# A two-layer streaming encoder: the 1/rms of the FFN norms moved behind the up projection, modulation units moved into the norm before the input projection

## What was changed

In the four FFNs the norm no longer makes x * rstd * scale + shift before the projection. `h_hi` and `h_lo` become head and tail of x * scale alone (`scale_head` on ACT, `scale_tail` on DVE), and the shift of both groups goes into two further columns of `h` (`shift_columns`), so up matmuls have 322 columns instead of 320. After an up step DVE multiplies both halves by `rstd` out of PSUM and copies the two columns out; ACT adds the shift's product as a bias within silu, for each group apart, and DVE adds it to `b` within the product. A block of x is scaled as soon as its `update` is done, so the first up step follows the last step of the stage before, and `sum_squares` stands ahead of that step's last block. Its operands get buffers apart from the mix (`mix_hi_b`, `mix_lo_b` in place of `h_hi`, `h_lo` in the output projection).

The input projection keeps its norm, in fewer steps: DVE makes x * scale * rstd, ACT adds the shift as a bias into the head, DVE makes the tail. Three pairs of modulation units are taken out of the first FFN's steps and stand at its end, two ahead of `sum_squares` and one behind it; their `select` follows in the first input step. `stay_busy` remains at the start of the program only. The lambda and rotary preparation moves into up steps 3 to 9, lambda's last part into a down step.

```diff
+TOKS = TOK + 2
+LAST_PAIRS = 3
...
+late = LAST_PAIRS if f == 0 else 0
+steps = {b: 2 + i * (24 if late else 26) // max(len(pairs) - late, 20) for i, b in enumerate(pairs[:len(pairs) - late])}
+steps.update({b: UP + DOWN for b in pairs[len(pairs) - late:]})
+return steps
...
-        for b in pairs_at(l, f, i):
+        late = pairs_at(l, f, UP + DOWN)
+        for b in pairs_at(l, f, i) + ([late[i - UP - DOWN + 3]] if late and i >= UP + DOWN - 3 else []):
             load_unit(2 * b)
...
-def sum_squares(n):
-    pe.wait_ge(sq_used, n + KB - 2)
-    pe.matmul(ps[:, 6, 0:TOK], ones[:], std[:], start=True, stop=False)
-    for kb in (KB - 2, KB - 1):
+def sum_squares(n, tail):
+    pe.wait_ge(sq_used, n + KB - tail)
+    mm = pe.matmul(ps[:, 6, 0:TOK], ones[:], std[:], start=True, stop=(tail == 0))
+    for kb in range(KB - tail, KB):
         pe.wait_ge(sq_ready, n + kb + 1)
-        pe.matmul(ps[:, 6, 0:TOK], ones[:], t_buf[:, kb % 2, :], start=False, stop=(kb == KB - 1))\
+        mm = pe.matmul(ps[:, 6, 0:TOK], ones[:], t_buf[:, kb % 2, :], start=False, stop=(kb == KB - 1))\
             .then_inc(sq_used, 1)
+    if not tail:
+        mm.then_inc(sum_done, 1)
...
-        return three(ps[:, 2 * u + hf, 0:TOK], w_hi[u][:, o:o + P], w_lo[u][:, o:o + P],
+        return three(ps[:, 2 * u + hf, 0:TOKS], w_hi[u][:, o:o + P], w_lo[u][:, o:o + P],
...
-def first_up_steps(l, s):
...
-        pe.wait_ge(hh_ready, n)
-        for u, hf in ((1, 0), (0, 0), (0, 1)):
...
-        pe.wait_ge(hl_ready, n)
...
+def first_up_step(l, s, n, sq0):
+    u = s % 2
+    banks(l, s, 0)
+    half_ready(l, s, 0, 0)
+    pe.wait_ge(shift_ready, n // 3 * 2 + (n % 3) // 2 + 1)
     for k in range(KB):
+        if k == KB - 1 and sq0:
+            sum_squares(sq0, 0)
+        pe.wait_ge(hh_ready, n * KB + k + 1)
+        for hf in range(2):
+            o, out = hf * W_STD + k * P, ps[:, 2 * u + hf, 0:TOKS]
+            pe.matmul(out, w_hi[u][:, o:o + P], h_hi[:, k, :], start=(k == 0), stop=False)
+            pe.matmul(out, w_lo[u][:, o:o + P], h_hi[:, k, :], start=False, stop=False)
+        pe.wait_ge(hl_ready, n * KB + k + 1)
+        for hf in range(2):
+            o, out = hf * W_STD + k * P, ps[:, 2 * u + hf, 0:TOKS]
+            mm = pe.matmul(out, w_hi[u][:, o:o + P], h_lo[:, k, :], start=False, stop=(k == KB - 1))
...
-    sq0 = KB + l * 3 * KB + (0 if f == 0 else 2 * KB)
-    first_up_steps(l, s0)
+    first_up_step(l, s0, l * 3 + 2 * f, (l * 3 + 2 * f) * KB)
+    up_step(l, s0 + 1, 0)
     for i in range(2, UP):
         up_step(l, s0 + i, 0, lambda: ada_between(l, f, i))
     for m in range(KB):
         down_step(l, s0 + UP + m, 0, f, m == 0, lambda: ada_between(l, f, UP + m))
-    wait_apart(pe, mod_taken, FFN_GROUPS[l, f][-1] + 1)
-    if f == 0 or l < DEPTH - 1:
-        sum_squares(sq0)
-        stay_busy()
+    if f == 0:
+        late = pairs_at(l, f, UP + DOWN)
+        for b in late[:2]:
+            ada_pair(b)
+        sum_squares((l * 3 + 1) * KB, 2)
+        ada_pair(late[2])
...
+    if n == 1:
+        wait_apart(pe, mod_taken, FFN_GROUPS[l, 0][-1] + 1)
...
-                None)
+                (lambda: select(FFN_GROUPS[l, 0][-1])) if i == 0 else None)
...
-    sum_squares(KB + l * 3 * KB + KB)
-    stay_busy()
...
+def norm_heads(l):
+    std_of(l * 3 + 1)
+    copy_rows(FFN_GROUPS[l, 0][-1])
     for kb in range(KB):
-        act.wait_ge(hf_ready, (l * 3 + i) * KB + kb + 1)
-        act.activation(h_hi[:, kb, :], f_buf[:, kb % 2, :], ACT.Copy).then_inc(hh_ready, 1)
+        act.wait_ge(hf_ready, l * KB + kb + 1)
+        for g, (a, b) in enumerate(GROUPS):
+            last = act.activation(h_hi[:, kb, a:b], f_buf[:, kb % 2, a:b], ACT.Identity,
+                                  bias=mod_col(g, 1, 0, kb))
+        last.then_inc(hh_ready, 1)
+def scale_head(n, kb):
+    act.wait_ge(x_ready, n * KB + kb + 1)
+    for g, (a, b) in enumerate(GROUPS):
+        last = act.activation(h_hi[:, kb, a:b], x[:, kb, a:b], ACT.Identity,
+                              scale=mod_col(g, n % 3, 1, kb))
+    last.then_inc(hh_ready, 1)
...
-    act.activation(t_buf[:, s % 2, :], ps[:, 2 * (s % 2), 0:TOK], ACT.Silu).then_inc(silu_ready, 1)
+    act.wait_ge(a_ready, n + 1)
+    for g, (a, b) in enumerate(GROUPS):
+        last = act.activation(t_buf[:, s % 2, a:b], t_buf[:, s % 2, a:b], ACT.Silu,
+                              bias=shift_w[:, s % 2, 0, g:g + 1])
+    last.then_inc(silu_ready, 1)
...
+def tail_blocks(l, f, m):
+    if f == 1 and l < DEPTH - 1:
+        scale_head(l * 3 + 3, m)
+    if f == 0 or l < DEPTH - 1:
+        square_down(l, f, m)
...
+        if m == DOWN - 1:
+            tail_blocks(l, f, m)
...
+        if m < DOWN - 1:
+            tail_blocks(l, f, m)
...
-        split(l, S_OUT + i + 2)
+        if i < OUT - 1:
+            split(l, S_OUT + i + 2)
         for m in (2 * i, 2 * i + 1):
...
-            act.wait_ge(x_ready, n + 1)
+            scale_head(l * 3 + 2, m)
...
-    norm_heads(l, 2)
+    split(l, S_OUT + OUT + 1)
+    std_of(l * 3 + 2)
...
+def norm(l):
+    rstd_of(l * 3 + 1)
+    def scaled(kb):
+        for g, (a, b) in enumerate(GROUPS):
+            last = dve.scalar_tensor_tensor(f_buf[:, kb % 2, a:b], x[:, kb, a:b], mod_col(g, 1, 1, kb),
+                                            rstd[:, a:b], ALU.mult, ALU.mult)
+        last.then_inc(hf_ready, 1)
+    scaled(0)
     for kb in range(KB):
+        if kb + 1 < KB:
+            scaled(kb + 1)
+        dve.wait_ge(hh_ready, (l * 3 + 1) * KB + kb + 1)
+        for g, (a, b) in enumerate(GROUPS):
+            last = dve.scalar_tensor_tensor(h_lo[:, kb, a:b], f_buf[:, kb % 2, a:b], mod_col(g, 1, 0, kb),
+                                            h_hi[:, kb, a:b], ALU.add, ALU.subtract)
+        last.then_inc(hl_ready, 1)
+        if kb == 2:
             split(l, S_IN + 1)
...
+def scale_tail(n, kb):
+    dve.wait_ge(hh_ready, n * KB + kb + 1)
+    for g, (a, b) in enumerate(GROUPS):
+        last = dve.scalar_tensor_tensor(h_lo[:, kb, a:b], x[:, kb, a:b], mod_col(g, n % 3, 1, kb),
+                                        h_hi[:, kb, a:b], ALU.mult, ALU.subtract)
+    last.then_inc(hl_ready, 1)
+def shift_columns(n):
+    m = n % 3 * 3 * KB
+    shift = mod[:, :, m:m + KB].rearrange("p g k -> p k g")
+    dve.tensor_copy(h_hi[:, :, TOK:TOKS], shift)
+    dve.drain()
+    dve.tensor_tensor(h_lo[:, :, TOK:TOKS], shift, h_hi[:, :, TOK:TOKS], ALU.subtract).then_inc(shift_ready, 1)
 def gate_up(l, s, j, f, i):
-    n = l * 2 * FB + f * FB + i + 2 * j
+    u, n = s % 2, l * 2 * FB + f * FB + i
+    nn = l * (STEPS // 2) + s // 2
+    dve.wait_ge(step_done, 2 * nn + u + 3)
+    dve.wait_ge(g_ready, n + 1)
+    dve.tensor_copy(shift_w[:, u], ps[:, 2 * u:2 * u + 2, TOK:TOKS])
+    dve.tensor_tensor(t_buf[:, u, :], ps[:, 2 * u, 0:TOK], rstd[:], ALU.mult).then_inc(a_ready, 1)
+    dve.tensor_tensor(f_buf[:, u, :], ps[:, 2 * u + 1, 0:TOK], rstd[:], ALU.mult)
+    dve.drain().then_inc(banks_free, 1)
     dve.wait_ge(silu_ready, n + 1)
-    dve.wait_ge(g_ready, n + 1)
-    dve.tensor_tensor(f_buf[:, s % 2, :], ps[:, 2 * (s % 2) + 1, 0:TOK], t_buf[:, s % 2, :], ALU.mult)\
-        .then_inc(gf_ready, 1)
-    dve.drain().then_inc(banks_free, 1)
+    for g, (a, b) in enumerate(GROUPS):
+        last = dve.scalar_tensor_tensor(f_buf[:, u, a:b], f_buf[:, u, a:b], shift_w[:, u, 1, g:g + 1],
+                                        t_buf[:, u, a:b], ALU.add, ALU.mult)
+    last.then_inc(gf_ready, 1)
...
+    if scales:
+        shift_columns(l * 3 + 3)
     for m in range(DOWN):
         down_evac(l, f, m)
+        if scales and m == 7:
+            scale_tail(l * 3 + 3, m)
         if m < 6 or m == 6 and (f == 0 or l < DEPTH - 1) or m == 7 and f == 1 and l < DEPTH - 1:
             split(l, s0 + UP + m + 2)
         for group in selects_at(l, f, UP + m):
             take(group)
+        if scales and m < 7:
+            scale_tail(l * 3 + 3, m)
+        if f == 0 and m == 1:
+            lam_last(l)
...
+        if i == 0:
+            shift_columns(l * 3 + 2)
+        if i < OUT - 1:
+            split(l, s + 2)
+        scale_tail(l * 3 + 2, 2 * i)
+        scale_tail(l * 3 + 2, 2 * i + 1)
+    split(l, S_OUT + OUT + 1)
+    rstd_of(l * 3 + 2)
...
-def norm_tails(l, i):
-    for kb in range(KB):
-        pool.wait_ge(hh_ready, (l * 3 + i) * KB + kb + 1)
-        pool.tensor_tensor(h_lo[:, kb, :], f_buf[:, kb % 2, :], h_hi[:, kb, :], ALU.subtract)\
-            .then_inc(hl_ready, 1)
```

162 lines of the change are left out of this document (78 added, 84 removed).

## What the kernel has to compute

```python
mod = silu(c) @ w_ada[l] + b_ada[l]                 # 3 sub-layers x (shift, scale, gate)
pre(t, i) = rms_norm(t, g_norm[l, i]) * (1 + scale_i) + shift_i
x = x + 0.5 * gate0 * swiglu(pre(x, 0), w_ff_up[l, 0], w_ff_down[l, 0])
mix = token_mix(pre(x, 1) @ w_in, ...) @ w_out      # retention and differential attention
x = x + gate1 * mix
x = x + 0.5 * gate2 * swiglu(pre(x, 2), w_ff_up[l, 1], w_ff_down[l, 1])
swiglu(h) = (silu(a) * b) @ w_down,  a, b = split(h @ w_up, 2)
```

## The kernel as it stood

| | us |
|---|---|
| median of 3 runs | 1558.37 (1558.11 to 1559.5) |
| the profiled execution | 1559.14, span 1557.3 |
| PE busy | 1464.5 (94%) |
| DVE / ACT / POOL busy | 801.7 / 553.1 / 463.9 |
| DMA | 261.25 MB, mean 168 GB/s |

### One profiled run, no edit

The page is one execution under the profiler, slowest core; times in us unless marked ns, Lnnn a source line. Parts: engine busy times, 40 slices in busy tenths (PEclk is TensorE's granted clock), DMA queues, the critical chain, the costliest instruction groups (busy, mean ns, idle before and its releaser), DMA issues.

```text
span 1557.3 us, 24061 instructions
## 1 busy us (share of the span) xinstructions
PE 1464.5 (94%) x9747; PEld 1292.7 (83%) x9747; DVE 801.7 (51%) x1118; ACT 553.1 (36%) x968; POOL 463.9 (30%) x338
## 2 busy tenths in 40 slices
PE   5999999999976999999999999999998689999998
PEld 2988989977754889999988999998776368999998
DVE  2644444476454564445556444545763637445553
ACT  3433333233434343334324333422434334333422
POOL 1433333243010143334324333342410103434432
PEclk7999999999965999999999999999999679999999
DMA  9887886335220357776556777852344005654651
GB/s 319 265 259 236 264 261 196 119 109 169 88 86 1 118 180 229 234 232 184 149 169 189 236 228 233 253 146 101 131 152 129 8 1 163 190 158 140 174 153 60
DMA packets 322655, 261.25 MB, mean 168 GB/s; under 512 B 8097, under 2 KB 288241, under 8 KB 322417
## 3 DMA queue, kind: packets, MB, share of 16 engines
q1 hardware_dynamic: 321152, 255.25, 53.2%
...
## 4 chain that ended last, share of the span: by engine, by line
PE 85%; DVE 5%; ACT 4%; DVEq 2%; SPq 2%; issue 2%; DMA 0%; ACTq 0%; POOL 0%
PE ps L524 21%; PE ps L526 20%; PE ps L525 20%; PE ps L691 4%; PE ps L550 4%; PE ps L696 4%; PE ps L692 4%; ACT arena L1038 1%; DVEq L1172 1%; PE ps L651 1%; SPq L432 1%; PE ps L598 1%; ACT w_hi L917 1%; PE ps L593 1%; SPq L411 1%
## 5 line engine op out<-in xcount | busy, mean ns | idle before, releaser
L1138 DVE TENSOR_TENSOR w_lo<-raw,w_hi 128x1024 fp32r<-128x1024 f32 (+3 forms) x304 | 483.2, 1631 | 131.7 <-ACT w_hi L917 128.3
L524 PE MATMUL ps<-h_hi,w_hi 128*128 128x320 f32 x1408 | 443.1, 315 | 3.0 <-DVE h_lo L1482 2.5
L917 ACT ACTIVATE w_hi<-raw 128x1024 fp32r<-128x1024 f32 (+1 forms) x304 | 324.8, 1119 | 326.7 <-PE ps L526 240.7
L526 PE MATMUL ps<-h_hi,w_lo 128*128 128x320 f32 x1408 | 436.5, 310 | 0.0
L525 PE MATMUL ps<-h_lo,w_hi 128*128 128x320 f32 x1408 | 436.4, 310 | 0.0
L1516 POOL TENSOR_TENSOR w_lo<-raw,w_hi 128x512 fp32r<-128x512 f32 (+1 forms) x112 | 212.5, 1897 | 585.2 <-ACT w_hi L917 585.2
L524 PEld LDWEIGHTS ps<-h_hi,w_hi 128*128 128x128 f32 x1408 | 265.6, 189 | 28.2 <-issue 28.0
L525 PEld LDWEIGHTS ps<-h_lo,w_hi 128*128 128x128 f32 x1408 | 265.9, 189 | 0.0
L526 PEld LDWEIGHTS ps<-h_hi,w_lo 128*128 128x128 f32 x1408 | 265.6, 189 | 0.0
L524 PE MATMUL ps<-g_hi,w_hi 128*128 128x320 f32 x704 | 218.5, 310 | 0.0
L526 PE MATMUL ps<-g_hi,w_lo 128*128 128x320 f32 x704 | 217.2, 308 | 0.0
...
## 6 DMA issues: line engine op xcount, KB each, us to landing
...
```

The lines of the kernel that those rows point to most:

```text
L524: pe.matmul(out, hi, mhi, start=start, stop=False)
L526: return pe.matmul(out, lo, mhi, start=False, stop=stop)
L917: act.activation(w_hi[s % 2][:, hf * w:(hf + 1) * w], raw[s % 2][:, hf * w:(hf + 1) * w], ACT.Copy).then_inc(hi_ready, 1)
L1138: dve.tensor_tensor(w_lo[s % 2][:, cols], raw[s % 2][:, cols], w_hi[s % 2][:, cols], ALU.subtract)\
```

## Measured

Run time went down by 1.8%.

The changed kernel takes **1529.18 us** (median of 4 runs, 1528.51 to 1531.07) against 1558.24 (1557.27 to 1559.5) for the kernel before in the same session: a ratio of 0.9816, 95% interval 0.9803 to 0.9828. The forecast was 1524.0 in a range of 1517 to 1535. So direction and range held, and some 5 us of the expected gain are missing. The profiled execution took 1529.22, its span is 1527.1 (before: 1557.3), and the two spans differ by 30.2, 1.1 more than the medians, since the profiled execution before was one of its longer ones.

The account below looks back on a forecast made before the run. Inside the FFNs PE alone was taken to set the pace, so only less PE work or waiting at edges helps. Terms: 31.9 + 0.4 + 5.2 - 3.7 = 33.8 us off 1558.37 gives 1524.6, rounded 1524; range 1517 to 1535.

Parts of the forecast that it names:

- The three up seams: Seams into three up projections: no wait left, each costs 14.76 us instead of about 25.4, gaining 31.9 us together.
- The rival of a new wait: Up seams: sum of squares or third step's weights come late, each seam loses 3.5 us, 1535; chance 0.12.
- The start: First FFN's start: unread matmuls remain, two up steps take 14.06 us instead of 14.48, gaining 0.4 us.
- The input projection's seams: Two seams from FFN into input projection: 4.2 us gained less 1.6 for the clock, 2.6 each, 5.2 us together.
- Pairs and chain: Input projection's seams: three pairs leaving mid-FFN give 3.5 us a seam; norm chain stays, first projection matmul 0.5 later.
- the stall of 1.24: Input projection's fourth block: PE's wait there goes, regaining 1.24 us a seam.
- the 1.6 that the prediction took at each wait: Input projection's seams: after longer PE idle the clock falls once to 1.2 GHz, costing 1.6 us a seam.
- Two more columns: Up matmuls: 4224 grow from 320 to 322 columns, 0.87 ns each, 3.7 us lost.
- a price in blocks: Up matmuls: columns charged per block, not singly; blocks of 64 would cost 118 us, 1639; larger blocks' chance 0.04.
- the clock did not stay up: Input projection's seams: rival that the clock stays up after the shorter seams, 1521; chance 0.24.
- blocks of 16 or more: Up matmuls: blocks of 16 cost 29 us, 1550, chance 0.02; blocks of 32 give 1580, larger blocks' chance 0.04.
- the gains would equal the losses: Whole change: rival that a block waits on something overlooked and nothing overlaps, about 1558; chance 0.02.

Follow-up runs that it names:

- e5: Changed kernel, but in the three up seams the sum of squares is asked for ahead of the first up step's block 0 instead of block 7: 1551.38 us.
- e4: Changed kernel, but the three late pairs of units of each layer stand again in the middle of the FFN; the seam holds only the sum: 1537.32 us.
- e1: Changed kernel, but up matmuls stream 320 columns instead of 322, rows of h keeping their stride of 322; shift left out: 1526.2 us, 147.8 ns a matmul.
- e8: Changed kernel, but h_hi and h_lo rows stand side by side in pairs 704 numbers apart, giving all h_hi rows one offset: 1536.38 us, 149.7 ns a matmul.
- e9: Kernel before the change, with only the rows of h lengthened from 320 to 322 numbers, still streaming 320 columns: 1566.28 us, ratio 1.0051.
- e6: Layout of e8, but up matmuls stream 324, 328, 336 and 320 columns in the four FFNs, shift left out: 1536.28 us.
- e2: Changed kernel, but each row of h takes 336 numbers, so blocks begin on multiples of 64 bytes; 322 columns streamed: 1536.06 us, 148.6 ns a matmul.
- e7: Changed kernel, but DVE makes the second product of each gate twice, the extra one unread: 1531.6 us, 148.4 ns a matmul.

## Review

### Why the prediction held, and what it missed

**The three up seams: right.** 31.9 us forecast, 31.8 measured (25.42 - 14.77, 25.38 - 14.80, 25.36 - 14.80), and the steps of its count too: the sum asked for at 6.2, 1/rms at 9.66, the two pieces of a head in 0.75 for 0.7. (The terms written for 1/rms, 6.9 + 0.5 + 2.15, add up to 9.55 and not to the 9.8 that stands there; it changes nothing, since the third step's weights were in time by either.) The rival of a new wait there didn't come true; e5 shows what it would have cost.

**The start: right in itself.** The first up product's stage is 0.3 longer, in which 1.9 of pace and 1.2 of a pair moved elsewhere leave 0.4 gained, as forecast. The 1.8 us of the later first matmul weren't in the count; the second profile of the same kernel began 2.3 earlier, so they are at least mostly chance.

**The input projection's seams: right in sum, for partly other reasons.** Forecast 5.2, measured 4.9. Pairs and chain gave 7.5 (2.61 + 5.05, plus 1.20 and less 1.36 for the pairs that changed their up product, by e4), not 6.0: the first projection matmul stands at 8.16 in both, not 0.5 later. The prediction let the chain stay and the pairs delay it. The pairs do delay it, by 0.61, but the new norm is shorter by as much: e4, which has it without pairs, takes 7.55. The projections themselves lost 2.65, not 0.7. That the two misses cancel is luck. Each got the lower clock (1.4), the select that now stands in its first step (0.44 by the starts of the rows around it, which the prediction left out) and the slower rows (432 x 1.8 ns, 0.8), and lost the stall of 1.24: 1.4 in sum, 1.26 and 1.39 measured. The Trainium skill (TensorE: Matmul & The Clock Gate, section "HAM oscillation — how this bites in real kernels") has a burst after an idle wait begin at half clock. In this run the trace agrees, 0.50 behind 3.46 us of idle time; over all runs the lower clock came in 15 of the 18 seams with that wait, in 11 of them from the first matmul on, and in the attention the same wait of 1.7 us was followed by either clock. So the 1.6 that the prediction took at each wait was near the usual price, but not a fixed one.

**Two more columns: the step that failed.** "22 x 4 x 48 = 4224 matmuls grow ... two cost 0.87 ns: 3.7 us lost." The columns by themselves cost 0.64 ns, 2.7 us (e1), in this layout; in e8's, where 320 columns run at full pace, they cost 3.0 ns. But they also lengthened the rows of h to 1288 bytes, and that costs 1.16 ns in every up matmul, 4.9 us, and 1.8 ns in every matmul of the input projection, 1.6 us, which the prediction counted at nothing. e9 shows it alone, in the kernel before: 147.8 for 146.6 and 231.9 for 229.9 ns, 5.4 us in the up steps and projections outside the seams. The prediction did see that "rows of `h` also begin at odd multiples of 8 bytes now", but only as a sign for a price in blocks; as a term of its own it wasn't bounded.

**The sum.** 31.8 + 0.4 + 4.9 - 7.1 (the pace in the 3936 up matmuls outside the seams) = 30.0, plus 1.9 from an attention that happened to be shorter, less 1.8 at the start and 0.2 at the end: 29.9, against 30.2 by the spans. Of the 33.8 forecast the rows of h took away 6.5; the columns came 1.0 cheaper, pairs and chain gave 1.5 more, and the rest (attention, start, select, clock) nets out at 0.4. By the medians the gain is 29.1, and the forecast, 1524.6 by its own sum, was put down as 1524, 0.6 too low. Of the rivals, the clock did not stay up in the input projection's seams of this run (it did in three seams of others), no new wait came in the up seams, and the columns are not charged in blocks of 16 or more (e6); that the gains would equal the losses is excluded by the seams.

**What stays open.** Why the rows' place costs. Rows on multiples of 64 bytes don't bring the pace back with 322 columns (e2; 320 columns on such rows weren't run). It isn't the work beside PE (e7, and the agreement of e9 with e1). One common offset keeps 320 columns at full pace (e6) but not 322 (e8). Which boundary or which pair of transfers meets there, no run shows. Nor is it shown what decides the clock behind the attention's first waits, or behind the 3.46 us of the input projection's seam, which was followed by the upper clock, a short or a long stretch of the lower one.
